# Tokens' first norm amid the context's heads; gate columns and a context norm queued earlier; mixed values copied ahead of bias loads

## The diff under test

Four moves, and two waits that go with them. Layer 0's first norm of the tokens is called after the third of the context's five slabs of heads, instead of after all five. The two streams' gate columns of the feed-forward are computed ahead of layer 0's attention. The context's first norm of layer 1 goes ahead of the tokens' first feed-forward product. GpSimd copies the mixed values before it issues the bias loads, and TensorE waits for these copies only in the pairs with a bias.

```diff
@@ act_heads (dve_heads in the same way)
-def act_heads(act, k, hd, stream, mods):
+def act_heads(act, k, hd, stream, mods, beside=none):
...
         if m is not None:
             act_mod_step(act, k, m, at + r)
+        beside(r)
@@ pe_attention
-    if hd.layer == 1:
-        pe.wait_ge(*k.ev("mixed_values", TT_X - 1))
...
+            if p.bias is not None:
+                pe.wait_ge(*k.ev("mixed_values", TT_X - 1))
@@ scalar_program (vector_program in the same way)
-        for t in range(0 if stream else tiles):
-            act_normed(act, k, (tag, 1), k.x, k.y, t, [k.ev("x_in"), k.ev("transposed", ("L0c", 1), DC - 1)])
...
-        act_heads(act, k, hd[0], stream, (0, MOD_AT[stream]))
+
+        def act_first_norm(r):
+            for t in range(TT_X if r == 2 else 0):
+                act_normed(act, k, ("L0x", 1), k.x, k.y, t, [k.ev("x_in"), k.ev("transposed", ("L0c", 1), DC - 1)])
+
+        act_heads(act, k, hd[0], stream, (0, MOD_AT[stream]), act_first_norm if stream else none)
...
-    act_mlp(act, k, "L0x", T_X, 2)
     for t in range(TT_C):
         act_normed(act, k, ("L1c", 1), k.cx, y2, t, [k.ev("added", ("L0c", "down"), t), k.ev("transposed", ("L0x", 2), DC - 1)])
+    act_mlp(act, k, "L0x", T_X, 2)
@@ vector_program
+    for stream in (1, 0):
+        dve_gate_cols(dve, k, (stage_name(0, stream), "g2"), k.mods[:, 0], 0, stream, 40, g0[3])
     for stream in (1, 0):
         tag, tiles = stage_name(0, stream), tiles_of[stream]
         dve_attention(dve, k, hd[0], tag, attention_pairs(k, hd[0], stream),
...
-    dve_gate_cols(dve, k, ("L0c", "g2"), k.mods[:, 0], 0, 1, 40, g0[3])
     copy_row(dve, k, ("L0c", "g2"), 1, [k.ev("gated", ("L0x", "out"), TT_X - 1)])
...
-    dve_gate_cols(dve, k, ("L0x", "g2"), k.mods[:, 0], 0, 0, 40, g0[3])
     copy_row(dve, k, ("L0x", "g2"), 1, [k.ev("gated", ("L0c", "down"), TT_C - 1)])
@@ gpsimd_program
+    pool_mixed_values(pool, k, hd[1])
     pool.wait_ge(*k.ev("gemm", (("L1x", "in"), 4, TT_X - 1)))
-    pool_bias(pool, k, hd[1], "L1x", attention_pairs(k, hd[1], 0), range(4))
-    pool_mixed_values(pool, k, hd[1])
-    pool_bias(pool, k, hd[1], "L1x", attention_pairs(k, hd[1], 0), range(4, 16))
+    pool_bias(pool, k, hd[1], "L1x", attention_pairs(k, hd[1], 0), range(16))
```

More of the change, by code:

```diff
@@ L871, in mod_step, with dve_heads @@
             act_mod_step(act, k, m, at + r)
+        beside(r)
     heads_in_order(act, k, hd, stream, group, values, mod_step)
-def dve_heads(dve, k, hd, stream, mods):
+def dve_heads(dve, k, hd, stream, mods, beside=none):
     def group(key, n, kind, t):
@@ L2903, in vector_program @@
         tag, tiles = stage_name(0, stream), tiles_of[stream]
-        for t in range(0 if stream else tiles):
-            dve_normed(dve, k, (tag, 1), k.x, k.y, t, [k.ev("transposed", ("L0c", 1), DC - 1)])
         dve_scale_cols(dve, k, (tag, 1), k.mods[:, 0], 0, stream, 8, g0[0])
@@ L2908, in vector_program, with dve_first_norm @@
                       [k.ev("columns", (tag, 1))])
-        dve_heads(dve, k, hd[0], stream, (0, MOD_AT[stream]))
+        def dve_first_norm(r):
+            for t in range(TT_X if r == 2 else 0):
+                dve_normed(dve, k, ("L0x", 1), k.x, k.y, t, [k.ev("transposed", ("L0c", 1), DC - 1)])
+        dve_heads(dve, k, hd[0], stream, (0, MOD_AT[stream]), dve_first_norm if stream else none)
+    for stream in (1, 0):
+        dve_gate_cols(dve, k, (stage_name(0, stream), "g2"), k.mods[:, 0], 0, stream, 40, g0[3])
     for stream in (1, 0):
@@ L2930, in vector_program @@
     dve_mlp_down(dve, k, "L0c", TT_C, k.cx, [k.ev("added", ("L0x", "out"), t) for t in range(TT_X)], none, 1)
-    dve_gate_cols(dve, k, ("L0x", "g2"), k.mods[:, 0], 0, 0, 40, g0[3])
     copy_row(dve, k, ("L0x", "g2"), 1, [k.ev("gated", ("L0c", "down"), TT_C - 1)])
-    dve_mlp(dve, k, "L0x", T_X, 2)
     for t in range(TT_C):
         dve_normed(dve, k, ("L1c", 1), k.cx, y2, t, [k.ev("transposed", ("L0x", 2), DC - 1)])
+    dve_mlp(dve, k, "L0x", T_X, 2)
     dve_scale_cols(dve, k, ("L1c", 1), k.mods[:, 1], 1, 1, 8, g1[0])
```

## The program it belongs to

```python
for l in range(2):
    mod_x, mod_c = s_x @ w_mod[l] + b_mod[l], s_c @ w_mod[l] + b_mod[l]   # shift, scale, gate, twice
    h_x = modulate(rms_norm(x, norm_g[l, 0]), sh1_x, sc1_x)
    h_c = modulate(rms_norm(ctx, norm_g[l, 0]), sh1_c, sc1_c)
    m_x, m_c = mixer(h_x, h_c, w_in[l], w_out[l], ...)   # heads, attention, projection
    x = x + g1_x * rms_norm(m_x, norm_g[l, 1])
    f_x = squared_relu_mlp(modulate(rms_norm(x, norm_g[l, 2]), sh2_x, sc2_x), w_mlp_in[l], w_mlp_out[l])
    x = x + g2_x * rms_norm(f_x, norm_g[l, 3])
    if l == 0:   # the same for ctx with g1_c, g2_c
        ...
```

## Baseline

| what | value |
|---|---|
| time, median of 3 runs | 3723.45 us (3723.37 to 3726.3) |
| the profiled execution's own time, and its span | 3724.64 us, 3722.7 us |
| TensorE busy | 3431.9 us (92%) |
| VectorE, ScalarE, GpSimd busy | 981.9, 632.7, 173.2 us |
| TensorE's share of the chain that ended last | 79% |
| mean granted TensorE clock | 0.965 |
| TensorE's last transposes of layer 0's context heads end | 122.40 us |
| TensorE's last work ahead of the layer-1 context transposes ends | 1123.47 us |

### Profiler output for the unedited kernel

The page is one execution under the profiler, slowest core; times in us unless marked ns, Lnnn a source line. Parts: engine busy times, 40 slices in busy tenths (PEclk is TensorE's granted clock), DMA queues, the critical chain, the costliest instruction groups (busy, mean ns, idle before and its releaser), DMA issues.

```text
span 3722.7 us, 39950 instructions
## 1 busy us (share of the span) xinstructions
PE 3431.9 (92%) x17124; PEld 1984.4 (53%) x17124; DVE 981.9 (26%) x2372; ACT 632.7 (17%) x1449; POOL 173.2 (5%) x197
## 2 busy tenths in 40 slices
PE   7997878999999999888999989999889999999996
PEld 3544655844444445464444434554466667666664
DVE  1325662101100012283110012267422122221212
ACT  1203642100100011263100011152110000000001
POOL 1100000000000011001000010022100000000000
PEclk9998999999999999899999999999979999999998
DMA  7321003662333222211121221101069999999996
GB/s 312 137 113 68 1 1 119 243 248 113 136 136 140 113 79 79 79 29 51 45 90 68 81 78 56 71 18 49 1 282 427 425 422 424 427 423 423 423 423 268
DMA packets 49664, 662.82 MB, mean 178 GB/s; under 512 B 6063, under 2 KB 6602, under 8 KB 9616
## 3 DMA queue, kind: packets, MB, share of 16 engines
q1 hardware_dynamic: 46960, 653.14, 42.7%
q0 software_dynamic: 2528, 7.13, 0.7%
HBM read 658.14 MB, written 2.10 MB: 177 GB/s over the span
## 4 chain that ended last, share of the span: by engine, by line
PE 79%; DVE 8%; DMA 5%; ACT 4%; issue 2%; POOL 1%; SPq 0%; DVEq 0%; POOLq 0%; ACTq 0%
PE psum L129 75%; PE psum L132 4%; ACT region L135 2%; DMA slab<-in_w_up 2%; DVE stats L151 2%; DVE region L138 1%; ACT junk L135 1%; DMA hT<-in_w_up 1%; POOL stats L138 1%; ACT y L135 1%; DVE region L148 1%; DVE y L148 1%; DMA slab<-in_w_down 1%; DVE psum L138 0%; DVE cx L138 0%
## 5 line engine op out<-in xcount | busy, mean ns | idle before, releaser
L129 PE MATMUL psum<-slab,region 128*64 128x256 f32 (+1 forms) x5024 | 997.9, 437 | 20.3 <-ACT region L135 7.3
L129 PEld LDWEIGHTS psum<-slab,region 128*64 128x64 f32 (+1 forms) x5024 | 518.9, 151 | 471.9 <-issue 330.7
L129 PE MATMUL psum<-hT,slab 128*128 128x512 f32 (+1 forms) x1956 | 749.0, 543 | 8.3 <-DVE hT L138 7.9
L129 PE MATMUL psum<-slab,hT 128*128 128x512 f32 (+2 forms) x1472 | 568.0, 542 | 1.4 <-DVE hT L145 1.4
L129 PEld LDWEIGHTS psum<-hT,slab 128*128 128x128 f32 x1956 | 373.1, 192 | 363.9 <-issue 338.2
L135 ACT ACTIVATE region<-psum 128x512 f32<-128x512 f32 (+2 forms) x440 | 175.8, 424 | 1769.5 <-PE psum L129 1357.6
L129 PE MATMUL psum<-region 128*64 128x256 f32 (+7 forms) x2628 | 373.5, 393 | 81.5 <-ACT region L135 67.9
L129 PEld LDWEIGHTS psum<-slab,hT 128*128 128x128 f32 x1472 | 271.9, 195 | 269.4 <-issue 264.5
L129 PEld LDWEIGHTS psum<-region 128*64 128x64 f32 (+3 forms) x2628 | 252.0, 166 | 180.3 <-ACT region L135 78.5
L138 DVE TENSOR_TENSOR region<-region 128x512 f32<-128x512 f32 (+7 forms) x187 | 91.3, 507 | 513.5 <-ACT region L135 511.7
L132 PE MATMUL psum<-ident,region 128*128 128x128 f32 x1176 | 189.7, 295 | 31.5 <-DVE region L148 11.2
(11 more groups left out here) (205 smaller groups left out, 1683.1 us busy)
## 6 DMA issues: line engine op xcount, KB each, us to landing
slab<-in_w_gate SPq DMA_DIRECT2D x39, 2048.0 KB, 16.0
slab<-in_w_up SPq DMA_DIRECT2D x38, 2048.0 KB, 14.8
slab<-in_w_down SPq DMA_DIRECT2D x38, 2048.0 KB, 19.9
slab<-in_w_mod SPq DMA_DIRECT2D x24, 2048.0 KB, 7.7
slab<-in_w_mlp_in SPq DMA_DIRECT2D x24, 2048.0 KB, 9.4
slab<-in_w_mlp_out SPq DMA_DIRECT2D x24, 2048.0 KB, 10.0
slab<-in_w_in SPq DMA_DIRECT2D x21, 2048.0 KB, 8.2
region<-in_w_gate SPq DMA_DIRECT2D x13, 2048.0 KB, 15.4
```

The lines of the kernel that those rows point to most:

```text
L129: return self.real.matmul(out, lhsT, rhs, start=start, stop=stop) if self.real else Dry()
```

## Timing with the edit

Faster: a run takes 1.0% less time than it did.

With the change the kernel takes 3685.28 us (median of 4 runs, 3682.99 to 3687.77) where the kernel before takes 3724.32 us beside it: a ratio of 0.9895, 95% interval 0.9877 to 0.9912, or 39.0 us less. The profiled execution took 3685.8 us, its span is 3683.8 us, and the mean granted TensorE clock is 0.968. The median is 0.7 us under the low end of the forecast range, 3686.

The account below looks back on a forecast made before the run. TensorE was taken as the working engine, idle where matmuls wait for late-queued short work. Savings of 9.3 + 8.9 + 5.5 + 5.0 + 3.4 = 32.1 us took 3723.45 to 3691.4; forecast 3692 us, range 3686 to 3703.

Parts of the forecast that it names:

- five waits: TensorE's waits for short work queued late on another engine; removing or shortening them was to save 32.1 us in sum.
- The direction: Whole kernel: faster by over 0.2% at chance 0.93, within 0.2% at 0.05, slower by over 0.2% at 0.02.
- The norm: Tokens' first norm, moved amid the context's heads: its ten microseconds on ScalarE should hide, saving 9.3 us.
- The first gate rows: Context's feed-forward: a 13.18 us wait, of which 8.9 is saved, since banks come free only from about 601.7 us.
- the gate columns: Both feed-forwards: gate rows wait for columns queued late on VectorE; ready columns save 8.9 us (context) and 5.5 (tokens).
- the context norm: Layer 1: TensorE idle from 1123.47 to 1128.80 us but for one transpose; norm ahead of the feed-forward saves 5.0 us.
- the mixed values: Copies holding attention to 1550.88 us; without them it waits for ScalarE's last copies, ending at 1547.44, saving 3.4 us.
- waits that come back: Small allowance on the sum for returning waits, taking the forecast from 3691.4 to 3692 us, range 3686 to 3703.
- drift: Experiments' rival: the change is worth its waits alone, the rest being drift between two executions; no chance given.
- The rows: Timeline rows before the change: TensorE ends the context's heads at 122.40 us, starts tokens' transposes in earnest at 132.25.
- The strongest way to a slower end: Denser TensorE work lowers its granted clock, 0.965 on average; two hundredths less costs some 70 us, giving about 3761.
- The fifth wait: Attention's start in layer 1, held by the copies of mixed values to 1550.88 us; 3.4 us to be saved.

## Looking back

### Why the prediction was right in its mechanism and short by seven microseconds

The change took 39.0 us off 3724.3 (ratio 0.9895, 0.9877 to 0.9912). The main cause is that TensorE lost five waits, all or in part: 31.1 us less idle time ahead of the work that waited, where the forecast had 32.1 us in sum. Some 6 to 7 us more came from TensorE's clock, which had dropped from 2.4 to 1.2 GHz in those waits and made the work just behind them slow.

- *The direction and the waits.* The forecast said 32.1 us from five waits, and each went where it said. The norm hides in ScalarE's gaps amid the heads (85.47 to 94.59 us) at no cost to them: the tokens' 32 transposes follow the heads without a gap. The first gate rows still wait, 4.34 us, for the banks that the modulation frees, as forecast, and attention starts behind ScalarE's last copies, as forecast.
- *The step that failed.* The sum took each wait as the whole of the gain: the work behind it was to take the same time afterwards, so that its clock stood in the sum at nothing. The traces show otherwise: over four stretches, each with a wait ahead of transposes or gate rows and the work behind it, the granted clock was 0.60, 0.54, 0.91 and 0.74, and over the same work after the change 1.00, 0.89, 1.00 and 1.00. By position in the two traces the norm gave 12.3 us where 9.3 was forecast, the gate columns 9.1 and 6.9 where 8.9 and 5.5 were, the context norm 6.6 where 5.0 was, and the mixed values 3.3 where 3.4 was: 38.2 against 32.1. The range allowed for waits that come back and reached only 5.4 us below the sum, so a term of this size ended just outside it.
- *Why this is the clock and not drift.* With the kernel before left as it was, every wait in place, and TensorE merely kept busy during four of them with products that nobody reads, the kernel took 3717.83 us where it took 3723.93 (ratio 0.9982, 0.9973 to 0.9990): 6.1 us from the clock alone. The same 29 transposes fell from 5.89 to 3.38 us.
- *The rows held the sign.* Of the tokens' transposes the forecast's rows show 13 in 3.04 us, 0.23 us each, in a group that the window of the timeline cut off (the whole is 29 in 5.89 us, 0.20 each). Four such transposes in the chain amid the heads took 0.44 us, 0.11 each. The forecast used only where the group starts; the time of one transpose would have shown that it ran at half speed.
- *The strongest way to a slower end* was to be a lower clock from denser work, 0.965 falling. It went the other way: 0.968. On this one core, denser work kept the clock up.
- *What the sum does not hold.* Five smaller shifts stand between the forecast waits and the end.
  - The profiled execution was 2.8 us ahead before any moved work began. At its start, four groups of 16 products of one shape took 3.41, 1.92, 3.57 and 1.92 us, where all four took 3.64 us before. This lead is not the change's: with the gate columns alone moved, and nothing touched that far, the context's heads ended 1.7 us earlier than before, and with the context norm and the copies alone 0.2 us later.
  - From the tokens' heads to the context's second norm 1.4 us were lost, 1.1 of them at the start of layer 0's attention: the granted clock was 0.77 there (264 to 271.5 us) where it was 1.00 over the same work before (279 to 286). With the norm moved alone, and with the waits filled with products, the clock there was 0.77 too and 1.3 and 1.4 us were lost; with the gate columns alone, or the context norm and the copies alone, it was 1.00 and nothing was. So this loss goes with the tokens' first transposes; why the clock falls there was not tried.
  - Another 2.3 us were gained between layer 1's context transposes and its attention, the same with the context norm and the copies alone: 0.8 us in the first products behind the transposes and 1.5 us in the first products of the tokens' heads, where the granted clock was 0.59 (1381 to 1388 us) before and 0.76 (1343 to 1350) after.
  - The fifth wait had slow work behind it as well: the first eight products of attention took 2.08 us before and 1.13 after.
  - The experts, whose weights stream at about 424 GB/s, lost some 5 us: from a product early in that part to the last one are 942.0 us before (2755.34 to 3697.36) and 947.0 after (2711.52 to 3658.50). In the profiles of the four experiments this took 941.9 to 944.9 us, so most of the loss may be chance; whether the change has any part in it was not tried.

The Trainium skill, "TensorE: Matmul & The Clock Gate", section "What's actually happening", says that the array's clock is gated to 1.2 GHz when TensorE has been idle and opens to 2.4 GHz once it has been busy. This case's trace agrees: 0.54 granted over a stretch with most of the 13.18 us wait and the work behind it, and 1.00 in three of the four stretches once the waits are gone or filled.

### What to carry to other kernels

A wait of the busiest engine costs more than its length if the granted clock falls in it: read the clock of the stretch behind the wait, and count the work there at its full-clock duration. Short work that is ready early (a column, a norm, a copy) belongs ahead of long work in an engine's list, in a gap where its consumer has banks and buffers to run on. And compare the time of one instruction behind a wait with that of the same instruction in dense work before the wait goes into a sum.

### What the runs showed of the hardware

Five waits of 4.6 to 13 us, one of them broken by three single transposes and one by a single one, were enough for the clock to fall, and the work behind them paid for it: float32 128x128 transposes took 0.20 us each (29 in 5.89 us) at the lower level and 0.12 (29 in 3.38 us) at the full one. Filler products on TensorE, 52 ahead of transposes and 52 ahead of gate rows, kept the clock at 1.00 over three of four waits (0.89 over the fourth) and the work behind them began no later; that won 6.1 us. A change of the clock in one stage can move it in another: layer 0's attention began at a granted 0.77 where the tokens' first transposes no longer ran at the lower level, and at 1.00 where they did.
